# Pairs and fours of experts in strict alternation, a pair in the last block

**Profile.** The page is one execution under the profiler, slowest core; times in us unless marked ns, Lnnn a source line. Parts: engine busy times, 40 slices in busy tenths (PEclk is TensorE's granted clock), DMA queues, the critical chain, the costliest instruction groups (busy, mean ns, idle before and its releaser), DMA issues.

```text
span 1732.5 us, 24690 instructions
## 1 busy us (share of the span) xinstructions
PE 1667.0 (96%) x9909; PEld 1025.9 (59%) x9909; DVE 757.6 (44%) x1488; ACT 334.7 (19%) x755; POOL 45.7 (3%) x86
## 2 busy tenths in 40 slices
PE   7999999999999999999999999999999999999998
PEld 3876644554444447888956445544444487778884
DVE  1658432222221215996773222221222457746864
ACT  1111400100000003561232001000000234321221
POOL 0100000000000000010000000000000000000000
PEclk9999999999999999999999999999999999999999
DMA  9978799999999998896358999999999886224421
GB/s 400 373 276 350 323 425 424 424 424 424 425 424 425 425 425 323 304 371 261 143 218 355 422 424 424 424 425 424 424 425 415 367 329 232 119 97 146 146 80 50
DMA packets 82091, 576.85 MB, mean 333 GB/s; under 512 B 9132, under 2 KB 11436, under 8 KB 12848
## 3 DMA queue, kind: packets, MB, share of 16 engines
q1 hardware_dynamic: 70992, 494.74, 69.4%
q0 software_dynamic: 10976, 80.43, 11.9%
HBM read 574.08 MB, written 1.06 MB: 332 GB/s over the span
## 4 chain that ended last, share of the span: by engine, by line
PE 65%; DMA 15%; SPq 12%; DVE 3%; ACT 2%; issue 2%; DVEq 0%; ACTq 0%
PE ps L340 62%; SPq L1638 10%; DMA slab<-in_moe_gu 9%; DMA cst<-in_moe_gu 3%; DMA wbuf<-in_moe_gu 2%; PE ps L344 2%; DMA wbuf<-in_ev_in 1%; ACT slab L347 1%; SPq L1660 1%; DVE hma L567 1%; PE ps L465 0%; SPq L1652 0%; DVE gds L788 0%; DMA wbuf<-in_ada 0%; SPq L633 0%
## 5 line engine op out<-in xcount | busy, mean ns | idle before, releaser
L340 PE MATMUL ps<-slab 128*128 128x128 f32 (+4 forms) x3672 | 564.1, 343 | 12.2 <-DMA slab<-in_moe_gu 7.9
L340 PEld LDWEIGHTS ps<-slab 128*128 128x128 f32 (+2 forms) x3672 | 353.4, 166 | 190.4 <-issue 166.5
L340 PE MATMUL ps<-hma,wbuf 128*128 128x256 f32 (+2 forms) x1584 | 352.1, 382 | 2.7 <-DVE hma L352 1.6
L340 PEld LDWEIGHTS ps<-hma,wbuf 128*128 128x128 f32 (+1 forms) x1584 | 292.7, 192 | 50.8 <-issue 9.4
L340 PE MATMUL ps<-wbuf,slab 128*32 128x512 f32 (+2 forms) x1048 | 298.7, 611 | 8.6 <-DMA wbuf<-in_moe_gu 8.6
L347 ACT ACTIVATE slab<-ps 128x256 f32<-128x256 f32 (+5 forms) x126 | 54.3, 439 | 845.8 <-PE ps L340 837.6
L340 PEld LDWEIGHTS ps<-wbuf,slab 128*32 128x32 f32 (+2 forms) x1048 | 91.2, 135 | 146.2 <-issue 129.4
L1906 DVE TENSOR_TENSOR slab<-ps,slab 128x256 f32<-128x256 f32 x44 | 18.7, 424 | 363.3 <-ACT slab L347 363.3
L567 DVE SCALAR_TENSOR_TENSOR hma<-wbuf,cs,hma 128x1024 f32<-128x1024 f32 x102 | 130.8, 1282 | 17.5 <-DMA wbuf<-in_ada 13.6
L340 PE MATMUL ps<-cst,slab 128*32 128x512 f32 (+5 forms) x532 | 127.8, 509 | 8.1 <-DMA cst<-in_moe_gu 8.0
L340 PE MATMUL ps<-hma,slab 128*32 128x512 f32 (+1 forms) x264 | 127.6, 625 | 5.9 <-DMA hma<-in_moe_gu 4.3
(11 more groups left out here) (296 smaller groups left out, 1437.5 us busy)
## 6 DMA issues: line engine op xcount, KB each, us to landing
wbuf<-in_moe_gu SPq DMA_DIRECT2D x121, 1024.0 KB, 22.1
wbuf<-in_ada POOLq DMA_DIRECT2D x60, 1024.0 KB, 7.0
slab<-in_moe_gu SPq DMA_DIRECT2D x45, 1024.0 KB, 25.3
cst<-in_moe_gu SPq DMA_DIRECT2D x41, 1024.0 KB, 24.0
wbuf<-in_moe_d SPq DMA_DIRECT2D x39, 1024.0 KB, 26.6
slab<-in_moe_d SPq DMA_DIRECT2D x35, 1024.0 KB, 25.3
hma<-in_moe_gu SPq DMA_DIRECT2D x31, 1024.0 KB, 24.2
wbuf<-in_od_in SPq DMA_DIRECT2D x30, 1024.0 KB, 5.4
```

The source lines that it names most:

```text
L340: return e.matmul(o, lhsT, rhs, start=start, stop=stop, skip_group_check=skip)
```

**Timings so far.**

| | before |
|---|---|
| median of three runs | 1732.11 us |
| the profiled execution's own time | 1734.28 us |
| its span | 1732.5 us |
| TensorE busy | 1667.0 us (96%) |
| VectorE busy | 757.6 us (44%) |
| ScalarE busy | 334.7 us (19%) |
| bytes moved by DMA | 576.85 MB, mean 333 GB/s |
| chain that ended last | PE 65%, DMA 15%, SyncE's queue 12% |
| mean granted clock of TensorE | 0.988 of full speed |

**Task.**

```python
def moe_ffn(h, router_w, router_b, w_gate, w_up, w_down, sh_gate, sh_up, sh_down):
    xf = h.reshape(B * S, D)                       # 256 tokens x 1024
    scores = jax.nn.sigmoid((xf @ router_w).astype(F32))
    ...                                            # group-limited top-k: 6 of 64 experts per token
    routed = routed_experts(xf, topi, topw, w_gate, w_up, w_down)
    shared = (jax.nn.silu(xf @ sh_gate) * (xf @ sh_up)) @ sh_down
    return (routed + shared).reshape(B, S, D)

# routed_experts, for every expert e and the tokens rt that chose it
    xb = xf[rt]
    hb = jax.nn.silu(xb @ w_gate[e]) * (xb @ w_up[e])      # 1024 -> 256
    yb = (hb @ w_down[e]).astype(F32) * rw[:, None]        # 256 -> 1024
    acc.at[rt].add(yb)
```

**Modification.** It swaps the order of pairs and fours from the ninth block on. The counts are the same (12 blocks of two and 10 of four), and so are the experts that pairs and fours get.

```diff
-TURN = "SS" + "QP" * 3 + "P" + "QP" * 6 + "Q"
+TURN = "SS" + "QP" * 10
```

**Estimate beforehand.** The weight queue, at 423 GB/s, was taken to bound the expert layers, with TensorE's work behind the last weight waits deciding. Second layer 4.9 us plus first layer 0.9 us gave 5.8 us, 1738 us; predicted 1737.5 us, range 1730.5 to 1743.

**Effect.** The kernel now needs 0.68% more time.

The changed kernel took 1743.32 us (median of four runs, 1742.68 to 1744.59) where the kernel before took 1730.89 us beside it. The ratio is 1.0068, with a 95% interval of 1.0052 to 1.0084: slower by 0.68%, which is 11.8 us of 1730.89 (the two medians lie 12.4 us apart). The changed time lies just above the predicted range, and the loss is twice the 5.8 us of the forecast's sum. The profiled execution has a span of 1742.0 us, against 1732.5 us before.

The account below looks back on a forecast made before the run.

Parts of the forecast that it names:

- the forecast's sum: Ends of both expert layers: 4.9 us later in the second and 0.9 us in the first, 5.8 us in all, 1738 us.
- the middle does not move: Middle of both expert layers: 192 transfers per layer in any order, pair and four equal on TensorE, so no change.
- the first layer loses 0.9 us: First layer's end: last gate/up half of the block before the last 5.0 us later, less 4.1 us for two fillers.
- the second layer loses 4.9 us: Second layer's end: first halves complete 9.9 us later, less 4.1 us for fillers and 0.9 us for the queue's dip.
- fewer fillers give 4.1 us back per layer: Last block of each layer: with a pair last, two fillers of 2.03 us go, 4.1 us less.
- nothing absorbs the loss: Behind both layers: each end feeds a norm that the next stage waits for, so the 5.8 us stay in full.
- The way to the other side: Stages after the layers: weights requested earlier win more than the end loses, 1729 us; chance of faster by over 0.3%: 0.12.

**Why the loss was twice the forecast.**

**The main cause.** In the expert layers weights come in at the limit of the queue. Behind the last block no weights of the layer are left to load, so whatever TensorE still has to do there behind the last landing makes the layer longer. A block of two and a block of four experts need the same time of TensorE (3.72 and 3.64 us for half of gate/up), because the experts of a block share the array side by side. By the Trainium skill (TensorE: Matmul & The Clock Gate, "Packing small matmuls") small matmuls at different places of the array run at the same time; the traces agree, with four 32-row matmuls in the time of two 64-row ones. But a four brings twelve weight transfers and a pair six. With a four last, eight transfers were still to land when its first gate/up halves were complete, 19.7 and 20.5 us in the two layers, and covered the 19.1 and 20.5 us that TensorE needs up to the down step. With a pair last, only four transfers, 9.9 us, cover 15.2 us in the first layer and 16.6 us in the second. The cover fell by 9.9 and 10.7 us, TensorE's work by 3.9 us in each layer (two fillers fewer in each; a filler is a matmul whose result nothing uses). The down step starts 5.3 and 6.8 us behind the last landing, where before it started within some 0.5 us of it. The layers, from the first to the last time that VectorE scales a block's result, are 5.4 and 6.3 us longer, 11.7 us together, and 11.8 us were measured. Swapping the last two blocks alone cost 0.83% (interval 0.61 to 1.05), changing the order of the ninth to the eighteenth block alone -0.03% (-0.16 to 0.11). With two pairs at the end the loss grew to 1.12% (0.95 to 1.28). Taking 3.6 us of TensorE's work out of each last block gained nothing in the old order, where the last transfer ends the layer (ratio 1.0000).

**That the middle does not move: right.** In the steady part the queue runs at 424 GB/s in either order, and with only the ninth to the eighteenth block swapped the time was the same (ratio 0.9997).

**That the first layer loses 0.9 us: wrong, it lost 5.4.** This is the step that failed, and it makes 4.5 of the 5.9 us by which the loss was larger than forecast. The forecast took the last gate/up half of the block before the last, counted the transfers behind it, and let the last block start a fixed time later. It said that this half, which landed at 621.6 us, had twelve transfers behind it while the block was a pair, and would have ten when it was a four. It had fourteen: two down weights of the pair and twelve transfers of the last four. Ten were right for the new order. The difference is four transfers, 9.9 us, not two, and less 4.1 us for two fillers it is 5.8 us. After the change the half landed at 630.82 us, 9.9 us later if the 0.7 us are added by which this execution entered the layer earlier. The last landing itself would have told: it came at 656.1 us before, 34.5 us behind that half, not 29.8.

**That the second layer loses 4.9 us: nearly right, it lost 6.3.** The forecast was 9.9 us for four transfers fewer behind the last block's first gate/up halves, less 4.1 us for two fillers, less 0.9 us for a dip of the queue that would go. The first two were about right: 10.7 us (the last eight transfers of the old order took 20.5 us, the last four of the new order 9.8) and 3.9 us. The 0.9 us did not come back. The dip to 349 GB/s ahead of the context load was real, but a transfer has landed when the last of its sixteen shares has, and through the dip these still came 2.4 us apart (1338.35, 1340.79, 1343.22 and 1345.65 us). The layer's last landing came 438.5 us behind the first scaling of a block's result before and 438.2 us after: 0.4 us at most. Both first gate/up halves of the last block were there at 1368.83 us, 10.3 us later than before if both are counted from the start of their layer.

**That fewer fillers give 4.1 us back per layer: right as a term, wrong as a picture.** TensorE's work up to the down step did fall, by 3.9 us in each layer. But in the old order the fillers stood in time that the last transfers needed: left out there, they gained nothing (ratio 1.0009, 0.9997 to 1.0021), and the down step waited for its last expert until 656.06 us. In the new order the one filler that is left in the first layer stands in TensorE's own chain: 2.06 us, from 652.91 to 654.97 us.

**That nothing absorbs the loss: right.** 276.0 us instead of 275.7 lie between the layers. The way to the other side, that earlier requests for the next stage's weights win more than the end loses, did not come true. The first request of the stage behind the first layer did go out at 649.4 us instead of 653.4, and the stretch between the layers became no shorter by it.

**What stays open.** With a scatter of 3.6 us left out of the last block in each layer, the changed order was to win 7.2 us and won about 3 (ratio 1.0051 against 1.0068, with intervals that overlap). The profile shows what took the rest. In the first layer the last block did need 3.9 us less, but TensorE had run the block before it partly at half clock and started it 2.1 us late, which leaves the 1.8 us that the layer became shorter. In the second layer TensorE waited 3.0 us for VectorE's work on the context rows and then ran part of the down step at half clock. So that work of TensorE alone sets the end of the changed kernel is measured directly in the first layer; in the second it is read from the chain of the changed kernel, where VectorE was free 0.93 us before it was needed. Why the clock falls behind such waits in one place and not in another is open. Nor was it tried whether a pair as the last block would end with its last transfer if the scatter stood elsewhere.

**What to carry to other kernels.**

Where weights stream through a kernel at the limit of the queue, the end of the stream is decided in the last block: count the transfers that are still to come when its first step can start, and set their time against the serial work up to the last step that needs them. A last block with few bytes and the same serial work ends later, not earlier: here by 5.4 and 6.3 us. Count transfers by listing them, own down weights included, and test the count against the last landing.

**What the runs showed of the hardware.**

**Shares of a transfer land far apart.** A transfer of 1024 KB signals in sixteen shares. In the kernel before the first share of the first layer's last transfer landed at 650.42 us and the last at 656.13, by the landing events of the trace; in the change the two are 6.2 us apart. In the kernel before, the shares of the weight transfers just behind the second layer's pause ahead of the context load came 2.5 us apart. By the Trainium skill (DMA: Bandwidth & Descriptors, "Why a DMA increments its semaphore by 16 and not by 1") the engines of a transfer finish independently; this is what the events show. So the rate of all engines falls well ahead of the last landing: in the first layer of the kernel before it was 279 GB/s from 650 to 652 us, and the last landing came at 656.13. The rate is a poor sign of when the weights are there.

**The clock falls behind short waits, and not always.** In the second layer after the change TensorE waited 1.35, 1.39 and 0.53 us for weights between 1345 and 1352 us, with short matmuls between, and went on at half its clock, 1.2 GHz instead of 2.4. Windows of the kernel after (stretch, busy time of TensorE, its weight loads, VectorE, ScalarE and GpSimd, granted clock, DMA share, GB/s):

```profile
1340.00:1350.00 10.00, 7.26 (x43) 1.51 (x40) 0.70 (x2) 0.00 (x0) 0.00 (x0) 0.95 1.01 424
1350.00:1355.00 5.00, 4.47 (x18) 0.81 (x20) 0.00 (x0) 0.00 (x0) 0.00 (x0) 0.50 1.01 426
1355.00:1360.00 5.00, 5.00 (x27) 2.22 (x20) 0.76 (x2) 0.38 (x1) 0.00 (x0) 0.91 1.02 428
```

In the first layer it waited in the same way, 0.28, 1.40 and 1.40 us up to 630.87 us, and the matmuls behind followed one another at full clock (0.43 us apart, where they were 0.85 us apart here). From this block's last gate/up half to the start of the next block it took 14.8 us there and 17.4 us here.

**Stretches of unchanged code differ by some us from profile to profile.** The stretch from the second layer's last scaling of a block's result to the end was 354.6 us in the profile before, 352.9 in the one after, and 350.0 with only the middle blocks swapped, a kernel whose times are those of before (ratio 0.9997). In the stretch from 1440 to 1470 us the granted clock was 0.89 before and 1.00 with the middle swapped. A difference of spans is therefore best read inside the stage that the change touches: 11.7 us here, where the spans differ by 9.5.
